# Dilated attention two heads at a time instead of one

## The chip, the cores and the metric

The kernel runs on one core of a Trainium2 chip. The metric is the device time of one execution in microseconds: the median of the runs of a kernel. For the kernel before it is 2862.99 us over three runs (2862.96 to 2863.93). A profiled execution, from which all rows below come, took 2860.81 us; the span from its first to its last instruction is 2858.7 us.

## The reference

A bidirectional encoder trunk: 1024 tokens of width 1024, two layers. Each layer projects the normalised input once and feeds four token mixers of width 256: A latent attention, B grouped-query attention, C dilated sliding-window attention, D windowed attention with a sink. Every mixer's output is gated, projected, merged with the others and added to the input. All arithmetic is fp32-like. The part that matters here is C:

```python
for gi, (w, r) in enumerate(DIL_PATTERNS):          # (128, 1), (512, 4), (2048, 16)
    o, lse = dilated_group(cq5[:, :, gi], ck5[:, :, gi], cv5[:, :, gi], r, w // (2 * r), dil_bias[gi])
    outs.append(o); lses.append(lse)
alpha = jax.nn.softmax(jnp.stack(lses, axis=0), axis=0)
y_c = jnp.sum(alpha[..., None] * jnp.stack(outs, axis=0), axis=0)
```

Each of the three groups has four heads of 64 channels. A group splits the sequence into r subsequences, and in each a token attends to the 64 positions on either side, with a position bias on the logits.

## The kernel before

Five engine programs are written out by hand and meet at semaphores. One loop over the two layers holds everything, so both layers run the same code. TensorE keeps fp32 precision by splitting an operand into a rounded high part and a rest and adding three products: `xh` by `wh`, `xl` by `wh`, `xh` by `wl`. A projection of 128 output channels over 512 tokens is therefore 24 products (`FILL_MMS`, 8 slices of the 1024 inputs in 3 forms), each 512 columns wide, into one PSUM bank. The kernel calls that a fill.

Mixer C is cut into six passes per layer: three dilation groups, by two pairs of heads. Group 0 has stride 1, group 1 stride 4, group 2 stride 8 (its dilation 16 is finished by a mask). A pass has 16 units, ordered tile by tile: unit 2i is the pair's first head in tile i of 128 tokens, unit 2i+1 its second head. A unit goes through these stages:

- TensorE, `logits` (lines 1006 and 1008): two 256-column products into PSUM bank 0 or 1.
- VectorE, `maxima` (line 1673): adds the bias, writes the logits to `prob` and their extreme to `cst`.
- ScalarE, `exps` (line 1363): the exponential with its sum.
- TensorE, `transposes` (line 1016): 1 or 2 pieces into PSUM bank 4 or 5; VectorE copies them to `ptsb` (line 1869).
- TensorE, `values` (line 1031): the value products, two instructions a piece; some pieces have 64 rows, at stride 4 one of the two, at stride 1 those of the first and last tile.
- ScalarE, `dilated_out` (line 1370): copies the output to `cst`; after a pair's second head it issues the store to `dil_out`.

The order of the work is a step loop, one unit per step in the kernel before. With the lags (2, 3, 4) TensorE's step s does the logits of unit s, the values of unit s-3, the transposes of unit s-2, and then, if the pass has any left, one group of up to four transposes of this pass's values (`value_transposes`, line 921; also through PSUM banks 4 and 5, emptied by ScalarE, line 1329). The last thing in a step is `PART` = 10 of the 144 products (line 900) that project keys, queries and values for the next pass: fills 0 and 1 are the keys, 2 and 3 the queries, 4 and 5 the values. The sixth pass does 8 products a step for the gate and for the keys of mixer D, and four tail steps do 4 each. Since 14 steps of 10 do 140 products, step 14 has 4 and step 15 none. Steps are counted from 0 in each pass.

PSUM has few banks to spare. From the second fill group of the mixer on, fills alternate between banks 2 and 3 (`fill_bank`), and before the first product of a fill TensorE waits in `wait_fill` until the fill two before has been emptied. ScalarE empties a key or query fill with two copies of 64 rows (`empty_fill`, line 1401), VectorE then subtracts them from the bank to get the rests (`stack_rests`, lines 1739 and 1742), and only then is the bank free. At strides 4 and 8 these four instructions read and write with a stride. A value fill is emptied by one ScalarE copy (line 1395). `emptied_in(j)` names the step in which ScalarE and VectorE empty fill j: the first one after the step that ends it, so 3, 5, 8, 10, 12 and 15. In its step, ScalarE's order is: exp, output copy, value group, fill. VectorE's is: maximum, copy of the transposed probabilities, fill.

The PSUM banks of transposes are handed out in the order in which `plan_units` asks for them (`tgroup`): bank 4 or 5 in turn, and `wait_tbank` makes TensorE wait until the group two before has been copied away.

Of the kernel before, what the change touches and what calls it, by code (L numbers as in the profile page):

```python
# [140 lines left out]
def build(nc, x, norm_g, w_in, q_norm_g, kv_norm_g, w_q_up, w_kv_up, gqa_q_g, gqa_k_g, win_sink,  # L141
          t5_table, w_branch, w_out, final_g, c_onehot, c_mask, c_rope_a, c_rope_b, c_ident,
          out):
    with ExitStack() as ctx:
# [244 lines left out]
        tiles = []  # L389
# [146 lines left out]

        def lags(u0):

            return (1, 2, 3) if units[u0]["ring"] == 2 else (2, 3, 4)

# [21 lines left out]
        def plan_units(u0, u1, y_by_tile, passes=()):  # L562
            y = []
            lt, lv, ly = lags(u0)
            for s in range(u0, u1 + ly):
                if u0 <= s - lt < u1:
                    u = units[s - lt]
                    for i in range(0, len(u["chunks"]), 4):
                        u["groups"].append((tgroup("dve"), u["chunks"][i:i + 4]))
                if passes:  # L570
                    p, i = divmod(s - u0, 16)
                    if p < len(passes) and i < len(passes[p]["v_groups"]):
                        passes[p]["v_groups"][i][0] = tgroup("act")
# [272 lines left out]
        def _(pe):  # L846
# [8 lines left out]
            with pe.Fori(0, DEPTH) as l:  # L855
# [256 lines left out]
                for b in branches:  # L1112
# [98 lines left out]
                    lt, lv, ly = lags(u0)  # L1211
                    keys_tile = branches[3]["passes"][0]["tiles"][:1]
                    if n >= 2:
                        for s in range(u0, u1 + ly):
                            k, i = divmod(s - u0, 16)
                            if s < u1:
                                if n == 2 and k and i == 0:
                                    wait_operands(b["passes"][k])
                                if s - 2 >= u0:

                                    pe.wait_ge(nm_set, s - 1)
                                logits(s)
                            if u0 <= s - lv < u1:
                                if n == 2 and (s - lv - u0) % 16 == 0:
                                    pe.wait_ge(t_freed_act, tgroups[b["passes"][(s - lv - u0) // 16]["v_groups"][-1][0]][1])
                                values(s - lv, u0)
                            if u0 <= s - lt < u1:
                                transposes(s - lt)
                            if n == 2 and s < u1:
                                if i < len(b["passes"][k]["v_groups"]):  # L1230
                                    value_transposes(b["passes"][k], i)
                                if k + 1 < len(b["passes"]):

                                    after = b["passes"][k + 1]
                                    fills_part(after["fill"], after["tiles"], PART * i, PART * (i + 1))
                                else:
                                    fills_part(b["gate_fill"], b["gate_tiles"] + keys_tile, GATE_PART * i, GATE_PART * (i + 1))
                            if n == 2 and s >= u1:
                                m = GATE_PART * 16 + TAIL_PART * (s - u1)
                                fills_part(b["gate_fill"], b["gate_tiles"] + keys_tile, m, m + TAIL_PART)  # L1240
# [73 lines left out]
        def _(act):  # L1314
# [7 lines left out]
            with act.Fori(0, DEPTH) as l:  # L1322
# [114 lines left out]
                for b in branches:  # L1437
# [71 lines left out]
                            if begun(s - 1):  # L1509
                                high_part(s - 1, 0)  # L1510
                    if n >= 2:
                        for s in range(u0, u1 + lv):
                            k, i = divmod(s - u0, 16)
                            after = b["passes"][k + 1] if n == 2 and k + 1 < len(b["passes"]) else None
                            if n == 2 and k == len(b["passes"]) - 1:
                                for j in range(2 * BC):
                                    if i == emptied_in(j, GATE_PART):
# [9 lines left out]
                            if n == 2 and s < u1 and i < len(b["passes"][k]["v_groups"]):  # L1527
                                empty_values(b["passes"][k], i, n)
                            if u0 <= s - lt < u1:
                                for g, chunks in units[s - lt]["groups"]:  # L1530
                                    if tgroups[g][0] == "act":
                                        if pg >= 2:
                                            act.wait_ge(pv_done, pg_unit[pg - 2] + 1)
                                        empty_group(g, ptsb[:, pg % 2, :], ps[:, 4 + g % 2, :])
                                    pg += 1
# [66 lines left out]
        def _(dve):  # L1602
# [10 lines left out]
            with dve.Fori(0, DEPTH) as l:  # L1613
# [148 lines left out]
                for b in branches:  # L1762
# [85 lines left out]
                        for f in range(b["passes"][0]["fill"], b["passes"][0]["fill_end"]):  # L1848
                            stack_rests(b["passes"][0], f)
                    if n >= 2:  # L1850
                        for s in range(u0, u1 + ly):
# [6 lines left out]
                            if u0 <= s - lt < u1:  # L1858
                                for g, chunks in units[s - lt]["groups"]:
                                    if tgroups[g][0] == "dve":  # L1860
                                        if pg >= 2:
                                            dve.wait_ge(pv_done, pg_unit[pg - 2] + 1)
                                        dve.wait_ge(t_ready, g + 1)
                                        i = 0
                                        while i < len(chunks):
                                            m, k = chunks[i][0], i
                                            while k < len(chunks) and chunks[k][0] == m:
                                                k += 1
                                            ins = dve.tensor_copy(ptsb[0:m, pg % 2, i * P:k * P],
                                                                  ps[0:m, 4 + g % 2, i * P:k * P])  # L1870
                                            i = k
                                        inc(ins, t_freed_dve)
                                    pg += 1
# [7 lines left out]
                            if n == 2 and k + 1 < len(b["passes"]):  # L1881
                                after = b["passes"][k + 1]
                                for j in range(2 * len(after["tiles"])):
                                    if i == emptied_in(j):
                                        stack_rests(after, after["fill"] + j)
                            if n == 2 and s >= u1 - 16:
                                for j in range(2 * BC):
                                    if s - (u1 - 16) == emptied_in(j, GATE_PART):
# [261 lines left out]
```

## Time and profile before

| | |
|---|---|
| median of 3 runs | 2862.99 us |
| profiled execution | 2860.81 us, span 2858.7 us |
| TensorE matmul | 2707.9 us busy (95% of the span), 13836 instructions |
| TensorE weight load | 2232.4 us (78%), beside the matmuls |
| VectorE | 1308.7 us (46%) |
| ScalarE | 1022.3 us (36%) |
| GpSimd | 731.0 us (26%) |
| chain of waits, by engine | PE 85%, DVE 8%, ACT 3%, issue 2% |
| chain of waits, line 900 | 22% |

PE is TensorE, PEld its weight loads, DVE VectorE, ACT ScalarE, POOL GpSimd. A matmul's row gives its start and its length, but matmuls overlap: what one costs is the distance from its start to the next one's. The chain of waits gives these distances directly. An arrow in a row names what ended the idle time before it. Line 900 is also used by other mixers, so stage by stage readings go by stretches of time.

### The profile page before, as it was taken

The numbers are of one execution on the slowest core, as the hardware profiler recorded it, in microseconds if no ns is written. First come the engines' busy times: TensorE is split into PE (matmuls) and PEld (weight loads), VectorE is DVE, ScalarE is ACT, GpSimd is POOL, SyncE is SP. The second block draws the span as 40 slices with busy tenths as digits, with TensorE's granted clock in tenths as the row PEclk, the third lists the DMA queues.
The fourth block names the chain that finished last, engine by engine and source line by source line (L and its number), as shares of the span: only waits on it lengthen the run. The fifth ranks groups of instructions, "written<-read, shape, count | busy, mean of one in ns | idle before, by whom it ended". The sixth has DMA issues, their size and how long they took to land.

```text
span 2858.7 us, 36929 instructions
## 1 busy us (share of the span) xinstructions
PE 2707.9 (95%) x13836; PEld 2232.4 (78%) x13836; DVE 1308.7 (46%) x2815; ACT 1022.3 (36%) x2085; POOL 731.0 (26%) x449
## 2 busy tenths in 40 slices
PE   7899999999999999999979999998999999999996
PEld 6677887878888878877776777877888888788875
DVE  3575366622343365523145734675234344555222
ACT  4364115511444525411135631174024444354012
POOL 2100331023333342222220014200343342322231
PEclk9999999999999999999989999999999999999998
DMA  7100111021111231112050002100211113211122
GB/s 242 30 1 10 49 40 28 1 59 45 41 44 40 67 94 35 32 47 96 23 186 16 1 19 56 41 12 1 67 46 41 45 41 106 54 29 38 44 97 80
DMA packets 203618, 146.00 MB, mean 51 GB/s; under 512 B 21112, under 2 KB 186616, under 8 KB 203400
## 3 DMA queue, kind: packets, MB, share of 16 engines
q1 hardware_dynamic: 189612, 137.08, 16.8%
q10 hardware_dynamic: 13824, 6.49, 0.8%
q8 instruction: 114, 1.87, 0.3%
q14 instruction: 68, 0.56, 0.1%
HBM read 124.44 MB, written 27.49 MB: 53 GB/s over the span
## 4 chain that ended last, share of the span: by engine, by line
PE 85%; DVE 8%; ACT 3%; issue 2%; DMA 1%; POOL 1%; SPq 0%; ACTq 0%; POOLq 0%; DVEq 0%; another core or an unknown queue 0%
PE ps L900 22%; PE ps L863 9%; PE ps L865 9%; PE ps L864 9%; PE ps L1006 5%; PE ps L1031 4%; PE ps L963 4%; PE ps L964 4%; PE ps L965 4%; PE ps L1079 3%; PE ps L1047 3%; PE ps L1016 2%; PE ps L1008 1%; DVE pt_slots L1831 1%; DVE nm L1667 1%
## 5 line engine op out<-in xcount | busy, mean ns | idle before, releaser
L2070 POOL CAST wh<-wraw 128x1024 fp32r<-128x1024 f32 (+2 forms) x162 | 179.1, 1105 | 2015.3 <-PE ps L865 810.7
L863 PE MATMUL ps<-xh,wh 128*128 128x512 f32 x1088 | 426.8, 392 | 2.2 <-ACT pt_split L1559 2.2
L2072 POOL TENSOR_TENSOR wl<-wraw,wh 128x1024 fp32r<-128x1024 f32 (+2 forms) x162 | 422.7, 2610 | 13.0
L865 PE MATMUL ps<-xh,wl 128*128 128x512 f32 x1088 | 423.9, 390 | 0.0
L864 PE MATMUL ps<-xl,wh 128*128 128x512 f32 x1088 | 423.5, 389 | 0.0
L900 PE MATMUL ps<-xh,wh 128*128 128x512 f32 x896 | 366.9, 409 | 3.2 <-ACT att L1385 1.2
L900 PE MATMUL ps<-xh,wl 128*128 128x512 f32 x896 | 357.6, 399 | 0.0
L900 PE MATMUL ps<-xl,wh 128*128 128x512 f32 x896 | 357.1, 399 | 0.0
L1414 ACT ACTIVATE gs<-ps 128x512 f32<-128x512 f32 x96 | 57.3, 599 | 515.7 <-PE ps L865 515.7
L863 PEld LDWEIGHTS ps<-xh,wh 128*128 128x128 f32 x1088 | 204.3, 188 | 44.1 <-ACT pt_split L1559 3.0
L865 PEld LDWEIGHTS ps<-xh,wl 128*128 128x128 f32 x1088 | 204.2, 188 | 43.0
L864 PEld LDWEIGHTS ps<-xl,wh 128*128 128x128 f32 x1088 | 204.4, 188 | 41.6
L963 PE MATMUL ps<-wh,xh 128*128 128x512 f32 (+1 forms) x512 | 199.1, 389 | 14.6 <-DVE xl L1748 10.1
L1831 DVE TENSOR_TENSOR pt_slots<-ps,pt_slots 128x512 fp32r<-128x512 f32 x256 | 171.9, 687 | 70.1 <-ACT pt_slots L1494 69.6
L1673 DVE CUSTOM_DVE_ANT_0 prob<-ps,biasb 128x256 f32<-128x256 f32 (+3 forms) x192 | 78.1, 407 | 271.4 <-PE ps L1008 270.2
L900 PEld LDWEIGHTS ps<-xh,wh 128*128 128x128 f32 x896 | 169.7, 189 | 35.9 <-issue 5.0
L964 PE MATMUL ps<-wl,xh 128*128 128x512 f32 (+1 forms) x512 | 196.8, 384 | 0.0
L965 PE MATMUL ps<-wh,xl 128*128 128x512 f32 (+1 forms) x512 | 196.5, 384 | 0.0
L900 PEld LDWEIGHTS ps<-xh,wl 128*128 128x128 f32 x896 | 169.4, 189 | 33.6
L900 PEld LDWEIGHTS ps<-xl,wh 128*128 128x128 f32 x896 | 169.7, 189 | 30.2 <-issue 1.0
L1363 ACT ACTIVATE prob<-prob,cst 128x192 f32<-128x192 f32 (+2 forms) x192 | 86.6, 451 | 286.5 <-DVE cst L1673 286.4
L1494 ACT ACTIVATE pt_slots<-ps 128x512 fp32r<-128x512 f32 x256 | 148.1, 597 | 82.1 <-PE ps L1047 76.5
(220 smaller groups left out, 4740.3 us busy)
## 6 DMA issues: line engine op xcount, KB each, us to landing
wraw<-in_w_in_dram SPq DMA_DIRECT2D x128, 512.0 KB, 3.9
xres<-acc SPq DMA_DIRECT2D x2, 4096.0 KB, 16.3
toep<-toep_row SPq DMA_DIRECT2D x32, 256.0 KB, 11.3
wraw<-in_w_branch_dram SPq DMA_DIRECT2D x64, 128.0 KB, 3.8
wraw<-in_w_out_dram SPq DMA_DIRECT2D x16, 512.0 KB, 3.7
acc<-xres SPq DMA_DIRECT2D x16, 512.0 KB, 7.4
dil_out<-cst ACTq DMA_DIRECT2D x96, 66.0 KB, 1.6
acc<-in_x_dram SPq DMA_DIRECT2D x8, 512.0 KB, 8.0
```

What stands on the lines that cost most here:

```text
L863: pe.matmul(dst, ah, bh, start=i == 0, stop=False)
L864: pe.matmul(dst, ah, bl, start=False, stop=False)
L865: last = pe.matmul(dst, al, bh, start=False, stop=i == len(ks) - 1)
L900: return pe.matmul(dst, w, x_part, start=m == 0, stop=m == 3 * len(ks) - 1)
L963: pe.matmul(dst, ah, bh, start=first, stop=False, skip_group_check=True)
L964: pe.matmul(dst, ah, bl, start=False, stop=False, skip_group_check=True)
L965: ins = pe.matmul(dst, al, bh, start=False, stop=last, skip_group_check=True)
L1006: ins = pe.matmul(dst, u["q"], u["k"][:, c:c + w], start=True, stop=rest is None)
L1494: inc(act.activation(pt_slots[:, x % SLOTS, 0, 4 * part:4 * part + 4, :], ps[:, 4 + g % 2, :].rearrange("p (j t) -> p j t", t=P), ACT.Copy ...
L1831: inc(dve.tensor_tensor(pt_slots[:, slot, 1, some, :], ps[:, 4 + g % 2, :].rearrange("p (j t) -> p j t", t=P), pt_slots[:, slot, 0, some, ...
L2070: inc(pool.tensor_copy(high, raw), w_hi)
L2072: ins = pool.tensor_tensor(rest, raw, high.bitcast(F32), ALU.subtract)
```

## The change

Mixer C is now walked in steps of two units, which are the two heads of one tile. TensorE's step does both logits, both values, both transposes, up to two value groups, and then twenty products (sixteen in the sixth pass, eight in each of two tail steps). The lags become (2, 4, 4). ScalarE does both exps, both output copies, up to two value groups, then the fills that are due; VectorE both maxima, the copies of both transposes, then the fills that are due. `due` replaces the test for a fill's step: a fill is emptied in the step pair that holds `emptied_in(j)`, rounded up to the even step (4, 6, 8, 10, 12, and 14 for the last). `plan_units` hands out the PSUM banks in the new order: two transposes, then the value groups. The other mixers' steps are as before.

```diff
         def lags(u0):
-            return (1, 2, 3) if units[u0]["ring"] == 2 else (2, 3, 4)
+            return (2, 4, 4) if units[u0]["who"] == "act" else (2, 3, 4)
+
+        def due(i, e, at_once):
+            return i - at_once < e <= i or i == 16 - at_once < e
...
         def plan_units(u0, u1, y_by_tile, passes=()):
...
-            for s in range(u0, u1 + ly):
-                if u0 <= s - lt < u1:
-                    u = units[s - lt]
-                    for i in range(0, len(u["chunks"]), 4):
-                        u["groups"].append((tgroup("dve"), u["chunks"][i:i + 4]))
+            at_once = 2 if passes else 1
+            for s in range(u0, u1 + ly, at_once):
+                for x in range(s, s + at_once):
+                    if u0 <= x - lt < u1:
+                        u = units[x - lt]
+                        for i in range(0, len(u["chunks"]), 4):
+                            u["groups"].append((tgroup("dve"), u["chunks"][i:i + 4]))
...
# TensorE
-                        for s in range(u0, u1 + ly):
+                        at_once = 2 if n == 2 else 1
+                        for s in range(u0, u1 + ly, at_once):
                             k, i = divmod(s - u0, 16)
+                            both = range(s, s + at_once)
                             if s < u1:
...
+                                for x in both:
+                                    if x - 2 >= u0:
+                                        pe.wait_ge(nm_set, x - 1)
+                                    logits(x)
+                            for x in both:
+                                if u0 <= x - lv < u1:
...
+                                    values(x - lv, u0)
+                            for x in both:
+                                if u0 <= x - lt < u1:
+                                    transposes(x - lt)
                             if n == 2 and s < u1:
-                                if i < len(b["passes"][k]["v_groups"]):
-                                    value_transposes(b["passes"][k], i)
+                                for v in range(i, i + 2):
+                                    if v < len(b["passes"][k]["v_groups"]):
+                                        value_transposes(b["passes"][k], v)
                                 if k + 1 < len(b["passes"]):
                                     after = b["passes"][k + 1]
-                                    fills_part(after["fill"], after["tiles"], PART * i, PART * (i + 1))
+                                    fills_part(after["fill"], after["tiles"], PART * i, PART * (i + 2))
...
# ScalarE
                             if s < u1:
-                                exps(s, u0)
+                                for x in both:
+                                    exps(x, u0)
                             if u0 <= s - lv and n == 2:
-                                dilated_out(s - lv)
+                                for x in both:
+                                    dilated_out(x - lv)
...
                             if after:
                                 for j in range(2 * len(after["tiles"])):
-                                    if i == emptied_in(j):
+                                    if due(i, emptied_in(j), at_once):
                                         empty_fill(after, j, n)
...
# VectorE
                             if s < u1:
-                                maxima(s, u0)
+                                for x in both:
+                                    maxima(x, u0)
...
-                                    if i == emptied_in(j):
+                                    if due(i, emptied_in(j), at_once):
                                         stack_rests(after, after["fill"] + j)
```

## Rows read from the trace of the kernel before

**Rows 1.** Busy time by stretch: PE, PEld, DVE, ACT, POOL, then clock, DMA
```profile
707.70:1001.50 293.80, 290.53 (x1593) 245.53 (x1594) 115.32 (x373) 133.72 (x369) 101.34 (x76) 1.00 0.19 49
579.00:588.00 9.00, 3.31 (x15) 2.25 (x13) 4.85 (x6) 4.37 (x5) 2.51 (x4) 0.99 0.03 2
588.00:591.00 3.00, 2.79 (x7) 1.92 (x7) 2.81 (x3) 0.00 (x0) 2.29 (x1) 0.50 0.79 212
```

**Rows 2.** Chain of waits, one step at stride 1: start, length, what
```profile
779.99 0.12 PE ps L1008
780.10 0.39 PE ps L1031 x4
780.50 0.23 PE ps L1016 x2
780.73 2.32 PE ps L900 x10
```

**Rows 3.** Timeline, pass 0, step 8: start, length, engine, line, operation
```profile
733.72 0.39 PE L1016 MATMUL ps<-ident,prob 128*128 128x128 f32 x2
734.00 0.51 ACT L1363 ACTIVATE prob<-prob,cst 128x256 f32<-128x256 f32 x1 [2.46 <-DVE cst L1673]
734.22 0.42 DVE L1869 COPY ptsb<-ps 128x256 f32<-128x256 f32 x1 [0.26 <-PE ps L1016]
...
735.11 1.21 ACT L1401 ACTIVATE yl<-ps 64x512 fp32r<-64x512 f32 x2 [0.40 <-ACT cst L1370]
...
735.73 1.39 DVE L1739 SCALAR_TENSOR_TENSOR yl<-ps,yl 64x512 fp32r<-64x512 f32 x2 [1.09 <-ACT yl L1401]
```

**Rows 4.** Timeline, pass 1 (stride 1), from step 8 to product 96
```profile
782.88 0.28 PE L1006 MATMUL ps<-bk_stack,yl 128*128 128x256 f32 x1
...
784.89 2.40 ACT L1401 ACTIVATE yh<-ps 64x512 fp32r<-64x512 f32 x2 [0.40 <-ACT cst L1370]
...
786.02 2.39 DVE L1739 SCALAR_TENSOR_TENSOR yh<-ps,yh 64x512 fp32r<-64x512 f32 x2 [1.59 <-ACT yh L1401]
...
788.55 0.48 PE L900 MATMUL ps<-xh,wh 128*128 128x512 f32 x1
...
788.87 0.40 PE L900 MATMUL ps<-xl,wh 128*128 128x512 f32 x1
```

**Rows 5.** Timeline, pass 2 (stride 4), step 8
```profile
834.19 0.28 PE L1006 MATMUL ps<-gs_split,yh 128*128 128x256 f32 x1
...
836.08 2.28 ACT L1401 ACTIVATE yl<-ps 64x512 fp32r<-64x512 f32 x2 [0.40 <-ACT cst L1370]
...
837.21 2.26 DVE L1739 SCALAR_TENSOR_TENSOR yl<-ps,yl 64x512 fp32r<-64x512 f32 x2 [1.09 <-ACT yl L1401]
...
837.67 0.28 PE L1006 MATMUL ps<-att_split,yh 128*128 128x256 f32 x1
```

**Rows 6.** Timeline, pass 4 (stride 8), from step 8 to product 96
```profile
937.31 0.28 PE L1006 MATMUL ps<-gs_split,yh 128*128 128x256 f32 x1
...
938.08 0.40 ACT L1363 ACTIVATE prob<-prob,cst 128x128 f32<-128x128 f32 x1 [2.21 <-DVE cst L1673]
...
939.08 2.47 ACT L1401 ACTIVATE yl<-ps 64x512 fp32r<-64x512 f32 x2 [0.40 <-ACT cst L1370]
...
940.13 0.28 PE L1006 MATMUL ps<-att_split,yh 128*128 128x256 f32 x1
...
942.78 0.47 PE L900 MATMUL ps<-xh,wh 128*128 128x512 f32 x1 [0.57 <-DVE yl L1739]
```

**Rows 7.** Timeline, pass 4, step 3: a strided key fill
```profile
924.48 2.18 ACT L1401 ACTIVATE bk_stack<-ps 64x512 fp32r<-64x512 f32 x2
...
925.58 2.18 DVE L1742 TENSOR_TENSOR bk_stack<-ps,bk_stack 64x512 fp32r<-64x512 f32 x2 [1.30 <-ACT bk_stack L1401]
```

**Rows 8.** Timeline, first step of pass 1: first logits, value transposes
```profile
754.69 0.36 PE L1006 MATMUL ps<-bk_stack,yl 128*128 128x256 f32 x1
...
756.30 0.60 PE L921 MATMUL ps<-ident,prob 128*128 128x128 f32 x4
```

More of the change, by code:

```diff
@@ L564, in plan_units @@
             lt, lv, ly = lags(u0)
-            for s in range(u0, u1 + ly):
-                if u0 <= s - lt < u1:
-                    u = units[s - lt]
-                    for i in range(0, len(u["chunks"]), 4):
-                        u["groups"].append((tgroup("dve"), u["chunks"][i:i + 4]))
[L570 to L573, printed above, removed]
+            at_once = 2 if passes else 1
[5 more added lines that the diff above has]
+                            u["groups"].append((tgroup("dve"), u["chunks"][i:i + 4]))
+                p, i = divmod(s - u0, 16)
+                for v in range(i, i + at_once):
+                    if passes and p < len(passes) and v < len(passes[p]["v_groups"]):
+                        passes[p]["v_groups"][v][0] = tgroup("act")
                 if y_by_tile and u0 <= s - ly < u1 and units[s - ly]["head"] == HEADS - 1:
@@ L1218, in _ @@
                                     wait_operands(b["passes"][k])
[L1219 to L1226, printed above, removed]
@@ L1227, in _ @@
-                            if u0 <= s - lt < u1:
-                                transposes(s - lt)
+                                for x in both:
[4 more added lines that the diff above has]
+                                if u0 <= x - lv < u1:
+                                    if n == 2 and (x - lv - u0) % 16 == 0:
+                                        pe.wait_ge(t_freed_act, tgroups[b["passes"][(x - lv - u0) // 16]["v_groups"][-1][0]][1])
+                                    values(x - lv, u0)
@@ L1232, in _ @@
                                 if k + 1 < len(b["passes"]):
                                     after = b["passes"][k + 1]
[L1235 removed]
+                                    fills_part(after["fill"], after["tiles"], PART * i, PART * (i + 2))
                                 else:
[L1237 removed]
+                                    fills_part(b["gate_fill"], b["gate_tiles"] + keys_tile, GATE_PART * i, GATE_PART * (i + 2))
@@ L1238, in _ @@
                             if n == 2 and s >= u1:
                                 m = GATE_PART * 16 + TAIL_PART * (s - u1)
-                                fills_part(b["gate_fill"], b["gate_tiles"] + keys_tile, m, m + TAIL_PART)
+                                fills_part(b["gate_fill"], b["gate_tiles"] + keys_tile, m, m + 2 * TAIL_PART)
                             if n == 3 and s < u1:
@@ L1511, in _ @@
                     if n >= 2:
-                        for s in range(u0, u1 + lv):
+                        at_once = 2 if n == 2 else 1
+                        for s in range(u0, u1 + lv, at_once):
                             k, i = divmod(s - u0, 16)
+                            both = range(s, s + at_once)
                             after = b["passes"][k + 1] if n == 2 and k + 1 < len(b["passes"]) else None
@@ L1516, in _ @@
                                 for j in range(2 * BC):
-                                    if i == emptied_in(j, GATE_PART):
+                                    if due(i, emptied_in(j, GATE_PART), at_once):
                                         silu_sigmoid(b, j)
@@ L1523, in _ @@
                             if s < u1:
-                                exps(s, u0)
+                                for x in both:
+                                    exps(x, u0)
                             if u0 <= s - lv and n == 2:
-                                dilated_out(s - lv)
[L1527 to L1535, printed above, removed]
+                                for x in both:
+                                    dilated_out(x - lv)
+                            for v in range(i, i + at_once):
+                                if n == 2 and s < u1 and v < len(b["passes"][k]["v_groups"]):
+                                    empty_values(b["passes"][k], v, n)
                             if after:
                                 for j in range(2 * len(after["tiles"])):
-                                    if i == emptied_in(j):
+                                    if due(i, emptied_in(j), at_once):
                                         empty_fill(after, j, n)
@@ L1850, in _ @@
                     if n >= 2:
-                        for s in range(u0, u1 + ly):
+                        at_once = 2 if n == 2 else 1
+                        for s in range(u0, u1 + ly, at_once):
+                            both = range(s, s + at_once)
                             if n == 2 and s < u1 and (s - u0) % 32 == 0:
@@ L1854, in _ @@
                             if s < u1:
-                                maxima(s, u0)
+                                for x in both:
+                                    maxima(x, u0)
                             if u0 <= s - lv < u1 and n != 2:
                                 outputs(s - lv)
-                            if u0 <= s - lt < u1:
-                                for g, chunks in units[s - lt]["groups"]:
+                            for x in both:
+                                for g, chunks in units[x - lt]["groups"] if u0 <= x - lt < u1 else []:
                                     if tgroups[g][0] == "dve":
@@ L1887, in _ @@
                                 for j in range(2 * BC):
-                                    if s - (u1 - 16) == emptied_in(j, GATE_PART):
+                                    if due(s - (u1 - 16), emptied_in(j, GATE_PART), at_once):
                                         silu(b, j)
```

## The prediction

> **What bounds the kernel now.** I read the table of stretches first. In the first layer's dilated stage (707.7 to 1001.5 us; the second layer runs the same loop body, so whatever happens here counts twice) TensorE is busy for 290.5 of 293.8 us at a granted clock of 1.00, that is 2.4 GHz, while VectorE and ScalarE are busy for 115 and 134 us [rows 1]. TensorE sets the end, and the other two engines matter only where it has to wait for them. The chain of waits says what a step is made of: 0.12 us for each of two logit products, 0.39 for four value products, 0.23 for two transposes, and 2.32 for ten 512-column products, 0.232 each [rows 2]. Together 3.18 us, with hardly a gap. So two questions decide the change: does TensorE issue anything less or faster, and what does it wait for in the new order?
>
> **What TensorE issues.** Nothing is removed. A step of two heads holds four logit products (0.48), eight value products (0.78), four transposes (0.46) and twenty products (4.64): 6.36 us, twice 3.18 [rows 2]. Half of the changes from short to long work go away, and the first product after short work does take 0.32 from start to start where the next come at 0.232 [rows 4, 2]. But these 0.09 us are part of the transposes' 0.23 in the chain: it is a weight load that the short instruction before it cannot cover, and in the new order the second unit's first transpose has that same place. I take the gain as zero. The other end: if all 48 dropped changes of a layer save 0.09, it is 4.3 us a layer, 8.6 in all; I keep that for the range.
>
> **What TensorE waits for: PSUM banks of the next pass's products.** A fill is 24 products into one bank; in passes 1 to 5 the fills alternate between two banks, so fill j may begin only when fill j-2 has been emptied (`wait_fill`). For keys and queries this means two ScalarE copies and two VectorE subtractions. Product 48 waits for fill 0, product 72 for fill 1, product 96 for fill 2, product 120 for fill 3.
>
> Before, fill 0 is complete in step 2 (steps counted from 0 in each pass), is emptied in step 3 (`emptied_in`), and is needed eight products into step 4: one whole step lies between the start of the emptying step and the step of need. Now `due` rounds the emptying step up to an even one: fills 0, 1, 2, 3 are emptied in steps 4, 6, 8, 10. And with twenty products per step, product 48 is the 9th of step 4, product 72 the 13th of step 6, product 96 the 17th of step 8. In these three the emptying and the need fall in the *same* step. ScalarE's order in that step is both exps, both output copies, then the fill. This is a race whose two sides I can read.
>
> *When is the bank free?* From the step's first logit product to ScalarE's fill copies, before: 2.01 us in a stride-1 pass [rows 4], 1.89 at stride 4 [rows 5], 1.77 at stride 8 [rows 6]; these are steps that also issue the store of the outputs, as every new step does. To this the change adds a second exp (0.51 at stride 1 [rows 3], 0.40 at stride 8 [rows 6], 0.46 taken between) and a second output copy (between 0 and the 0.60 that a copy and its store leave between exp and fill [rows 3]; I take 0.10, since it brings no second store). So the fill copies start at 2.62, 2.45 and 2.27. From there to the end of VectorE's second subtraction is 2.01 where the next pass has stride 1 [rows 3], and TensorE resumes 0.14 after it [rows 4]: 2.15. Strided key fills need 3.28 + 0.14 = 3.42 [rows 7], query fills 3.66, 3.53 and 3.70 [rows 4, 5, 6].
> Bank free, after the step's start: pass 0 4.77; pass 1 6.04 for keys, 6.28 for queries; passes 2 and 3 5.87 and 5.98; pass 4 5.69 and 5.97.
>
> *When does TensorE want it?* The short part of a pair is 1.72 at stride 1 [rows 2], 2 x (3.48 - 2.32) = 2.32 at stride 4 [rows 5], 2 x (2.82 - 2.32) = 1.00 at stride 8 [rows 6]. Step 4 of a stride-1 pass multiplies the first tile, whose 64-row pieces cost what they cost at stride 4, 0.30 per unit more: 0.6. The 9th, 13th and 17th products come 1.86, 2.78 and 3.71 later. So: passes 0 and 1 4.18, 4.50, 5.43; passes 2 and 3 4.18, 5.10, 6.03; pass 4 2.86, 3.78, 4.71.
>
> *The difference, plus the 0.09 of a first product:* pass 0 0.68 + 0.36 + 0 = 1.0; pass 1 1.95 + 1.63 + 0.94 = 4.5; passes 2 and 3 1.78 + 0.86 + 0 = 2.6 each; pass 4 2.92 + 2.00 + 1.35 = 6.3. Together 17.1 us a layer. Product 120 now opens step 12, a step and more after its fill's emptying step began: no wait. The gate fills of pass 5 come at 16 a step and are emptied a step ahead: none.
> The same arithmetic on the kernel before finds its two waits: product 96 of pass 1 wanted at 782.88 + 3.18 + 0.86 + 1.39 = 788.31 and issued at 788.55 [rows 4], and of pass 4 wanted at 940.13 + 0.50 + 1.39 = 942.02 and issued at 942.78 [rows 6]. With the 0.09 these are 0.33 and 0.85, which the new waits replace: 17.1 - 1.2 = 15.9 a layer, 31.8 in two.
>
> **Transposes of the values.** They share two PSUM banks with the probabilities. In the new order (two transposes, then one or two value groups) the first value group needs the bank that the first transpose has just filled. VectorE's copy starts 0.50 after the transposes and lasts 0.42 [rows 3]; with 0.14 to resume and the transposes at 2 x 0.63 = 1.26, TensorE could go on at 2.32 where it is ready at 1.72: 0.6. This happens in the first step of five passes and the second step of four: 5.4 us a layer. Before, the first step of those five passes loses about as much for another reason (it follows two steps with few products): value transposes at 1.61 after the step's start where 0.86 would do [rows 8], 0.75 in this one, taken for all five: 3.8. The new first step waits less there. Net 1.6 a layer, 3.3 in all; the ends are -7.5 (no new waits) and +11 (the old ones stay).
>
> **What moves without a price.** ScalarE and VectorE do the same instructions, and a step of two heads leaves them idle more than half the time [rows 1]. Score maxima find a free slot: the store of the pair four earlier was issued two steps before. POOL's weight splits and SP's loads follow fills that keep their order. The tail runs 2 x 8 instead of 4 x 4 products, with eight behind the last value product as before.
>
> **Sum.** 31.8 + 3.3 = 35.1 us on the profiled execution's 2860.8 gives 2895.9; the median of the runs lies 2.2 above that execution: 2898.
>
> The clock speaks against the change, too. Within the 9 us from 579, TensorE was busy for 3.3 us at a mean clock of 0.99, and in the 3 us after that the clock was 0.50, which is 1.2 GHz [rows 1]. The Trainium skill (TensorE: Matmul & The Clock Gate, "Why this matters for your kernels") says that idle gaps between bursts of matmuls in mid-kernel bring the throttled clock back. By that rule the new waits would be charged twice; by the row a pause can also pass without it, so I count nothing and make it a rival.
>
> **Rivals.** A: *the waits are shorter than I add up*, because ScalarE's second exp and output copy cost the fill nothing: up to 0.6 less in each of the 12 waits of a layer, 7.0, so 14 in two: 2884. For it: ScalarE idles 2.2 to 2.5 us before an exp today [rows 3, 6], and the bank's time is pieced together from steps of one head; against: those idle stretches end with the step's own maximum, and the second exp starts behind the first.
> B, the other side: *faster*. If ScalarE gets to the fills before the exps of the step (its copies would have to begin 0.8 us after the step's start, not 2.3 to 2.6), no wait for a bank remains, the old 1.2 a layer go away too, and halved changes of work give 8.6: 2863 - 2.4 - 8.6 + 3 = 2855. Against it: the fills stand behind the exps in the code.
> C: *the clock falls after the longer pauses*: six a layer above 1.6 us, each followed by 3 us at half the clock, which loses 1.5: 12 x 1.5 = 18, so 2916.
> D: the waits are there, and the saved changes of work plus vanished waits balance them: within 0.2%, 2863.
>
> **How the numbers follow.** Forecast 0.70, A 0.13, C 0.08, B 0.05, D 0.04. The range goes from A less 2 us of the saved changes, 2882, to C, 2916. A difference of 0.2% (5.7 us) is about what a measurement tells from none: slower 0.91, same 0.04, faster 0.05.
>
> **What would show it.** Right: TensorE waiting for VectorE's subtractions (lines of `stack_rests`) at the 9th product of step 4 and the 13th of step 6 in passes 0 to 4 and at the 17th of step 8 in passes 1 and 4, longest (2.9) in pass 4; waits of 0.6 before value transposes; a stage about 17.5 us longer in each layer; sums of short and long work unchanged. Wrong: no such waits, a 512-column product slower or faster than 0.232 over the stage, or clock stretches of 0.50 in it.

## The result and the profile after

The changed kernel takes 2903.5 us (median of 4 runs, 2902.8 to 2909.0), the kernel before on the same chip 2863.5 (4 runs): 1.0143 times as long, with a 95% interval of 1.0125 to 1.016. It is 40 us slower; forecast were 35, in a range that held it. The profiled execution of the changed kernel took 2908.98 us, span 2906.9, so the rows below come from its longest run, 5.5 us above the median.

First the table of stretches, for the dilated stage of either layer (columns as in [rows 1]):

```profile
707.70:1023.20 315.50, 294.51 (x1593) 246.43 (x1594) 108.80 (x372) 132.21 (x369) 101.56 (x76) 1.00 0.18 45
2146.60:2463.60 317.00, 295.97 (x1593) 247.48 (x1594) 108.86 (x372) 132.38 (x369) 101.51 (x76) 0.99 0.17 45
```

The first layer's stage holds the same 1593 products as before and is 21.7 us longer, yet TensorE is busy for only 4.0 us more, at the edges of the pauses, where a product counts with its full 0.39 to 0.47 us and not with the 0.232 to the next one's start. 21.0 us of the stage are now idle, against 3.3 [rows 1]. So the time went into waiting. In the second layer the stage took 23.1 us more than before (from its first logit product to the last product of its tail 316.9 us, before 293.8). The stretches outside these two hold the same work. Between the two executions they differ by 0.2 us ahead of the first stage, by -1.4 right behind it, where a wait of 1.1 for VectorE is gone, by 5.4 in the rest up to the second stage, and by -0.9 behind that.

What it waits for, from 700 to 1030 us (engine, its line, the engine, buffer and line waited for; total us, times, longest):

```profile
PE ps L906 <- DVE bk_stack L1752: 7.8, 6, 2.5
PE ps L906 <- DVE att_split L1752: 6.1, 4, 1.8
PE ps L927 <- DVE ptsb L1882: 4.3, 9, 0.6
PE ps L906 <- DVE yl L1749: 1.4, 2, 1.2
PE ps L906 <- DVE yh L1749: 1.1, 2, 0.9
PE ps L1012 <- ACT prob L1407: 0.8, 1, 0.8
```

Lines 1749 and 1752 are the two subtractions of `stack_rests`, the last step of emptying a PSUM bank; 906 is the product that wants the bank. There are 14 such waits in the layer, and nine at the transposes of the values (927). Before, the same list had, for this stage:

```profile
PE ps L1031 <- DVE ptsb L1869: 2.4, 6, 0.5
...
PE ps L1006 <- ACT prob L1395: 0.8, 1, 0.8
PE ps L900 <- DVE yl L1739: 0.6, 1, 0.6
...
```

These are the value products, the first logit product of the stage (the last row above), and a product of a fill; one group of value transposes waited 0.2.

One step of two heads at stride 1, from the chain of waits, against [rows 2]:

```profile
741.33 0.12 PE ps L1012
...
741.80 0.84 PE ps L1037 x8
742.64 0.45 PE ps L1022 x4
743.08 4.56 PE ps L906 x20
747.64 0.12 PE ps L1012
```

It is 6.31 us from logits to logits, where two steps before took 6.34. Twenty products take 4.56 where twice ten took 4.64, but the eight value products take 0.84 where twice four took 0.78. Halving the changes of work gave 0.03 in such a step; at stride 8 a step of two heads without a wait is 0 to 0.04 longer than two of one.

Now a wait. Pass 1, step 8, which empties fill 2 and needs its bank for product 96, on ScalarE:

```profile
789.88 0.51 ACT L1375 ACTIVATE prob<-prob,cst 128x256 f32<-128x256 f32 x1 [4.01 <-DVE cst L1683]
...
790.38 0.49 ACT L1375 ACTIVATE prob<-prob,cst 128x256 f32<-128x256 f32 x1
...
791.00 0.34 ACT L1382 ACTIVATE cst<-ps 128x64 f32<-128x64 f32 x2
791.37 0.33 ACTq L1392 DMA_DIRECT2D dil_out<-cst  x1
791.74 2.45 ACT L1413 ACTIVATE yh<-ps 64x512 fp32r<-64x512 f32 x2 [0.40 <-ACT cst L1382]
```

and the same step on TensorE, from its first logit product to product 96:

```profile
788.98 0.28 PE L1012 MATMUL ps<-bk_stack,yl 128*128 128x256 f32 x1
...
794.16 0.39 PE L906 MATMUL ps<-xh,wl 128*128 128x512 f32 x1
795.40 0.47 PE L906 MATMUL ps<-xh,wh 128*128 128x512 f32 x1 [0.85 <-DVE yh L1749]
```

Two exps, two output copies and a store stand in front of the fill, in the forecast order. The fill copies start 2.76 after the step's start (forecast 2.62), and from there to product 96 it is 3.66, to the hundredth as in [rows 4]. TensorE waits 1.1 us where 0.94 were forecast.

Pass 2, step 8 (stride 4, [rows 5]), where no wait was forecast for product 96, on ScalarE:

```profile
845.56 0.45 ACT L1375 ACTIVATE prob<-prob,cst 128x192 f32<-128x192 f32 x1 [3.97 <-DVE cst L1683]
846.01 0.44 ACT L1375 ACTIVATE prob<-prob,cst 128x192 f32<-128x192 f32 x1
...
846.57 0.50 ACT L1382 ACTIVATE cst<-ps 128x64 f32<-128x64 f32 x2
...
847.47 2.45 ACT L1413 ACTIVATE yl<-ps 64x512 fp32r<-64x512 f32 x2 [0.40 <-ACT cst L1382]
```

and on TensorE:

```profile
844.72 0.28 PE L1012 MATMUL ps<-gs_split,yh 128*128 128x256 f32 x1
...
845.28 1.52 PE L1037 MATMUL ps<-rows_buf,ptsb 64*128 64x64 f32 x8
...
851.17 0.47 PE L906 MATMUL ps<-xh,wh 128*128 128x512 f32 x1 [0.28 <-DVE yl L1749]
```

The value products with their 64-row pieces run until 846.80. The second output copy starts only behind the second head's, at 846.84, so the pair of copies takes 0.50, and the fill starts 2.75 after the step's start, not 2.45. From there to product 96 it is 3.70, where [rows 5] have 3.53. Together that makes product 96 late by 0.5.

The longest wait, pass 4, step 4, once more in the second layer, on TensorE:

```profile
2384.22 0.39 PE L906 MATMUL ps<-xh,wl 128*128 128x512 f32 x1
2387.12 0.77 PE L906 MATMUL ps<-xh,wh 128*128 128x512 f32 x1 [2.52 <-DVE bk_stack L1752]
2387.69 0.63 PE L906 MATMUL ps<-xl,wh 128*128 128x512 f32 x1
2388.11 0.63 PE L906 MATMUL ps<-xh,wl 128*128 128x512 f32 x1
```

and the stretch behind the pause in the table of stretches:

```profile
2387.10:2390.30 3.20, 3.18 (x8) 2.52 (x9) 0.00 (x0) 0.00 (x0) 3.07 (x3) 0.50 0.22 34
```

After the pause the products come 0.43 apart instead of 0.232, at a granted clock of 0.50, which is 1.2 GHz: about 1.6 us for eight of them. The same pause in the first layer (2.5 us idle before 948.21) was followed by products at 0.232.

### The profile page after: what moved, and what is told of

It is laid out like the page before. It is cut to its first block, busy times and chain, and to the rows that moved or that the text cites. A ratio compares the mean times of both kernels' runs of the same rounds, so it can differ in the third digit from the quotient of the medians.

```text
span 2906.9 us, 36929 instructions
## 1 busy us (share of the span) xinstructions
PE 2722.4 (94%) x13836; PEld 2238.4 (77%) x13836; DVE 1294.5 (45%) x2815; ACT 1020.3 (35%) x2085; POOL 730.3 (25%) x449
## 3 DMA queue, kind: packets, MB, share of 16 engines
q1 hardware_dynamic: 189612, 137.08, 16.4%
## 4 chain that ended last, share of the span: by engine, by line
PE 81%; DVE 8%; ACT 5%; issue 2%; POOL 1%; DMA 1%; SPq 0%; ACTq 0%; POOLq 0%; DVEq 0%; another core or an unknown queue 0%
PE ps L906 20%; PE ps L869 9%; PE ps L871 9%; PE ps L870 9%; PE ps L1012 5%; PE ps L969 4%; PE ps L970 4%; PE ps L971 4%; PE ps L1037 4%; PE ps L1085 3%; PE ps L1053 3%; DVE pt_slots L1841 2%; PE ps L1022 1%; PE ps L1014 1%; DVE nm L1677 1%
```

## The experiments

All edits are to the walk of the dilated stage. Each ratio is to runs of the kernel before on the same chip: medians 2864.4 (19 runs, for e1 to e4), 2863.9 (15, for e5 to e7) and 2861.6 (17, for e8 and e3_again).

| kernel | heads a step | what differs | us | against before |
|---|---|---|---|---|
| the change | 2 | | 2903.5 | 1.0143 (1.0125 to 1.016) |
| e1 | 2 | fills emptied at the head of the step | 2868.9 | 1.0016 (1.0006 to 1.0026) |
| e2 | 2 | value groups between the products | 2898.2 | 1.0113 (1.0096 to 1.013) |
| e3 | 2 | both | 2856.1 | 0.9972 (0.9963 to 0.9982) |
| e3_again | 2 | the same kernel as e3 | 2854.9 | 0.9967 (0.9954 to 0.9979) |
| e4 | 2 | all fills ahead of the output copies | 2897.8 | 1.0114 (1.0095 to 1.0134) |
| e5 | 2 | so, but fill 5 left at the end | 2892.6 | 1.0094 (1.0079 to 1.0109) |
| e6 | 1 | before, fills 0 and 1 emptied a step later | 2899.8 | 1.0133 (1.0117 to 1.0148) |
| e7 | 1 | before, fills at the head of the step | 2867.5 | 1.0013 (1.0004 to 1.0022) |
| e8 | 1 | before, value groups between the products | 2861.9 | 0.9999 (0.999 to 1.0007) |

**e1_fills_first: take the race away.**

```diff
 # ScalarE, and in the same way VectorE with stack_rests ahead of maxima
+                            if after:
+                                for j in range(2 * len(after["tiles"])):
+                                    if due(i, emptied_in(j), at_once) and emptied_in(j) <= i:
+                                        empty_fill(after, j, n)
                             if s < u1:
                                 for x in both:
                                     exps(x, u0)
...
-                                    if due(i, emptied_in(j), at_once):
+                                    if due(i, emptied_in(j), at_once) and emptied_in(j) > i:
                                         empty_fill(after, j, n)
```

> The changed kernel with one difference: ScalarE and VectorE empty the fills that are due at the head of their step, before the exps and the maxima, instead of at its end. TensorE's order is untouched. Theory (the time is TensorE waiting for PSUM banks that are emptied in the step that needs them): the fill copies then run in the idle time at the end of the step before, all 14 waits of a layer go away (20.1 us a layer by the changed kernel's profile), 2903.5 - 40 = 2863, and the trace shows no wait of TensorE for the subtractions. Rival 1 (pairs of heads and bursts of twenty products cost by themselves, by longer ways through ScalarE and VectorE): no gain, about 2903, or slower because the exps now come later. Rival 2 (the clock falls after pauses and that is a good part of the loss): less than half of the 40 us comes back through the waits, and clock stretches of 0.50 remain in the stage.

Measured: 2868.9. (Fill 5 stays at the end of step 14.) TensorE's waits from 700 to 1030 us, without those of the next mixer:

```profile
PE ps L927 <- DVE ptsb L1892: 4.4, 9, 0.6
PE ps L1012 <- ACT prob L1407: 0.8, 1, 0.8
...
```

Every bank wait is gone, and with them about 35 of the 40 us: they make the change slow. What stays against the kernel before is 4.5 us, and the nine waits at the transposes of the values are still there. The expected 2863 was 6 us short. The stage is 1.7 us longer a layer than before: the waits alone (-1.2 and +1.6) give 0.4, the other steps add 0.9 and the tail of the stage 0.3. Between the two profiled executions, of this kernel and of the change, the stages differ by 41.4 us in all, 1.6 of it the half clock; the medians differ by less, as the change's execution lies 5.5 us above its median.

**e2_values_midway: take the value transposes out of the wait.**

```diff
+                                for half in range(2):
...
+                                        fills_part(after["fill"], after["tiles"], PART * (i + half), PART * (i + half + 1))
...
+                                    for v in range(i, i + 2) if half == 0 else []:
+                                        if v < len(b["passes"][k]["v_groups"]):
+                                            value_transposes(b["passes"][k], v)
```

> The changed kernel with one difference: TensorE does the groups of value transposes between the tenth and the eleventh product of the step, not right behind the transposes of the probabilities. The order of the PSUM banks is the same. Theory (each first value group waits 0.6 us for VectorE's copy of the transpose just made, nine times a layer): 2903.5 - 10.8 = about 2893, the waits for banks of fills stay as long as they were. Rival 1 (pairs cost by themselves): about 2903. A second rival: the value groups delay the pass's first values or the next fills, and it is slower than 2904.

Measured: 2898.2. The waits at the transposes are gone, and the bank waits are those of the change:

```profile
PE ps L906 <- DVE bk_stack L1754: 7.8, 6, 2.5
PE ps L906 <- DVE att_split L1754: 5.9, 4, 1.8
PE ps L906 <- DVE yl L1751: 1.5, 2, 1.2
PE ps L906 <- DVE yh L1751: 1.1, 2, 0.8
...
```

The stage is 17.3 and 16.9 us longer than before (the change: 21.7 and 23.1). In both layers the wait of pass 4, step 4 was followed by products at half the clock, some 1.6 us each, where the change has this in the second layer alone. With that the stages of the two profiled executions still differ by 10.6 us, as expected (10.8). The medians differ by 5.3 only; no profile shows where the other runs of the change were shorter, so that gap stays open.

**e3_both and e3_again: no waits at all.** The two edits above together.

> Both differences together: fills emptied at the head of the step, value transposes midway. Theory: both kinds of waits go away, 2903.5 - 40 - 11 = 2852, which is 11 us less than the kernel before, because that one still loses time at the start of each pass. Rival 1: about 2903. If the two only hide one another's waits: about 2863.

> e3_both once more, on the same chip as e8_one_head_values_midway and in five rounds: 2856 +- 3, 0.2 to 0.4% below the kernel before, if the first result was no accident of its chip.

Measured: 2856.1, and 2854.9 on another occasion: 0.28 and 0.33% below the kernel before, the fastest version of this study, 3 to 4 us above the theory's 2852. The stage of the first execution:

```profile
707.70:997.50 289.80, 289.02 (x1590) 246.68 (x1589) 107.56 (x370) 130.62 (x366) 102.40 (x76) 1.00 0.19 49
```

289.8 us where the kernel before has 293.8, and 0.8 us idle where that has 3.3 [rows 1]; the second layer's stage is 4.2 us shorter. Step by step against the kernel before, the first steps of passes 1 to 5 are 4.2 us shorter in all and the two old bank waits (1.1) are gone; the other steps add 0.9 and the tail of the stage 0.3.

**e4_fills_before_outputs: only the output copies out of the way.**

```diff
                             if s < u1:
                                 for x in both:
                                     exps(x, u0)
+                            if after:
+                                for j in range(2 * len(after["tiles"])):
+                                    if due(i, emptied_in(j), at_once):
+                                        empty_fill(after, j, n)
                             if u0 <= s - lv and n == 2:
                                 for x in both:
                                     dilated_out(x - lv)
```

> The changed kernel with one difference on ScalarE alone: the fills that are due come right behind the two exps, before the two output copies and the store, instead of after them. Theory: by the changed kernel's trace the fill copies start 0.86, 1.01 and 0.84 us sooner (strides 1, 4, 8), each wait shrinks by that or to nothing, 11.5 us a layer: 2903.5 - 23 = 2880. Rival 1: about 2903. Rival 2 (clock): between, with the waits shorter but the clock stretches unchanged.

Measured: 2897.8, a miss. The bank waits shrink (16.4 us in the list of the change, 7.9 here), but a new one comes up:

```profile
PE ps L906 <- DVE bk_stack L1752: 4.4, 5, 1.8
PE ps L927 <- DVE ptsb L1882: 4.3, 9, 0.6
PE ps L906 <- DVE att_split L1752: 3.1, 4, 1.2
PE ps L1037 <- ACT cst L1382: 1.7, 5, 0.3
...
PE ps L906 <- DVE yl L1749: 0.4, 1, 0.4
```

Line 1037, the value products, now wait for output copies, once at the head of each of five passes. Fill 5 is complete only with the fourth product of step 14, and ScalarE now holds step 14's output copies back behind it.

**e5_fill5_left: the same without that mistake.** As in e1, `emptied_in(j) <= i` goes with the early place and `emptied_in(j) > i` with the late one.

> The changed kernel with fills 0 to 4 emptied on ScalarE between the exps and the output copies, as in e4_fills_before_outputs, but fill 5 left at the end of step 14, where the changed kernel has it. If e4's shortfall is fill 5 in front of step 14's output copies (the value products of each next pass's first step came 0.5 us later, five times a layer), those waits go and the time is e4's 2897.8 less 2 x 5 x 0.5 = 5: 2893, with the first step of a pass back at 7.8 to 8.6 us. Rival: the first step is longer for another reason (the copies of step 0 itself), and the time stays at 2898. Either way the bank waits should be e4's, about 0.8 shorter each than in the changed kernel, since the two output copies with their wait for the value products are what stood in front of the fill.

Measured: 2892.6. The bank waits are those of e4, and the new wait is gone:

```profile
PE ps L906 <- DVE bk_stack L1756: 4.4, 5, 1.8
PE ps L927 <- DVE ptsb L1886: 4.4, 9, 0.6
PE ps L906 <- DVE att_split L1756: 3.3, 4, 1.2
...
```

The first steps of the passes are back at the change's length. The stage is 9.1 us shorter than the change's in the first layer and 10.4 in the second, 1.6 of these being the half clock there: about 9 a layer is what the two output copies and the store in front of the fills cost, where e4 had expected 11.5. The medians differ by 10.9 us only: the profiled execution of the change is 5.5 us above its median, and outside the stages that of e5 is 3.6 longer than that of the change.

**e6_late_one_head: the race without pairs.**

```diff
 # the kernel before, ScalarE and VectorE
-                                    if i == emptied_in(j):
+                                    if i == min(emptied_in(j) + emptied_in(j) % 2, 15):
```

> The kernel before, one head a step with ten products, in which only the emptying of fills 0 and 1 is put off by one step, to the even steps 4 and 6 that the change uses (fills 2, 3, 4 and 5 stay in 8, 10, 12 and 15). My theory is a race of emptying against need, in which pairing has no part of its own: fill copies start 2.01, 1.89 and 1.77 after the step's start, bank free 4.16 in pass 0, 5.43 in pass 1, 5.31 in passes 2 and 3, 5.19 in pass 4; product 48 is wanted 3.02 after the start of step 4 (2.36 in pass 4), product 72 at 4.50, 5.10 or 3.78 after the start of step 6. Waits with the 0.09: 1.2 + 2.5 + 2 x 2.4 + 2.9 for fill 0 and 0 + 1.0 + 2 x 0.3 + 1.5 for fill 1, 14.5 a layer: 2864 + 29 = 2893. Rival: the waits belong to steps of two heads (their double load on ScalarE), and one head a step hides a step's delay: 2864 to 2870.

Measured: 2899.8. One head a step does not hide the delay:

```profile
PE ps L900 <- DVE bk_stack L1742: 6.8, 4, 2.6
PE ps L900 <- DVE att_split L1742: 5.0, 3, 2.2
PE ps L1031 <- DVE ptsb L1869: 2.4, 6, 0.5
...
```

By the distance from one step's logits to the next step's, the waits for fill 0 cost 1.23, 2.43, 2.31 (pass 3) and 2.83 (pass 4) where 1.2, 2.5, 2.4 and 2.9 were expected, and those for fill 1 0, 0.99, 0.36, 0.35 and 1.44 against 0, 1.0, 0.3, 0.3 and 1.5. Pass 2 shows 5.34 for fill 0, of which 3 us are products at a granted clock of 0.50 behind the wait; the second layer has two such stretches, shorter ones. They cost some 3 us a layer in the profiled execution, about 6 of the 6.8 us that the expected 2893 lacks.

**e7_one_head_fills_first: the cure without pairs.** The fills of the kernel before at the head of their step, ahead of `exps` and `maxima`.

> The kernel before, one head a step, with the fills emptied at the head of their step on ScalarE and VectorE, before exp and maximum. It takes away the two bank waits of before and nothing else: 0.33 + 0.85 a layer, 2864.4 - 2.4 = 2862. Set against e3_both (2856, steps of two heads without a wait) it says what pairing gives by itself: by my theory nothing in the issue of the work, so that the rest of e3's gain is the wait that opens each pass of the kernel before (2.4 to 3.8 a layer), still there here. Rival: fills at the head of the step are what gains in e3, and this kernel reaches 2856 too; or fill copies in front of the exp delay the transposes two steps on, and it is slower than before, 2868.

Measured: 2867.5, not faster: as the second rival has it, though on VectorE rather than ScalarE. The bank waits of before are gone, but the value products now wait for `ptsb` eleven times, 4.3 us in all, where before it was six times and 2.4:

```profile
PE ps L1031 <- DVE ptsb L1875: 4.3, 11, 0.6
```

VectorE in pass 1, from the step that empties fill 1:

```profile
775.32 1.10 DVE L1742 TENSOR_TENSOR att_split<-ps,att_split 64x512 fp32r<-64x512 f32 x1
776.45 0.42 DVE L1673 CUSTOM_DVE_ANT_0 prob<-ps,biasb 128x256 f32<-128x256 f32 x1
...
776.80 0.42 DVE L1875 COPY ptsb<-ps 128x256 f32<-128x256 f32 x1
```

and TensorE's value products in the step that began at 776.49:

```profile
777.37 0.63 PE L1031 MATMUL ps<-att,ptsb 128*128 128x64 f32 x4 [0.48 <-DVE ptsb L1875]
```

The logits of the step before were issued by 773.43; their maximum starts at 776.45, behind the subtractions, and the copy of that step's transposes comes behind it. In steps of one head the next step wants that copy at once. In steps of two, with lags of (2, 4, 4), the values come a whole step of 6 us later, and e1 shows no such wait.

**e8_one_head_values_midway: the other half of e3 without pairs.**

```diff
 # the kernel before, TensorE
+                                for half in range(2):
...
+                                        fills_part(after["fill"], after["tiles"], PART * i + 5 * half, PART * i + 5 * half + 5)
...
+                                    if half == 0 and i < len(b["passes"][k]["v_groups"]):
+                                        value_transposes(b["passes"][k], i)
```

> The kernel before, one head a step, with each value group moved from ahead of the step's products to the middle of them (five products, or four in the sixth pass, stand ahead of it). Is what e3_both gains over the kernel before to be had without steps of two heads? My theory: no. The wait that opens a pass before stands at the value products (line 1031), not at the value transposes, because the step ahead of it has no products to cover the copies; nothing of that moves: stage and time as before, 2863 to 2865. Rival: the place of the value groups alone makes the gain (it was worth 5.9 a layer in steps of two heads): 2864 - 8 to 12, so 2852 to 2856.

Measured: 2861.9, the same as before. The wait that opens a pass is still there:

```profile
PE ps L1031 <- DVE ptsb L1871: 2.4, 6, 0.5
...
```

Neither half of e3 gains anything in steps of one head (both at once were not run there). The pairs take nothing off the work; with their lags of (2, 4, 4) they put a whole step between the copy of the transposes and its use, and that pays only where the fills and the value groups are out of the way. Steps of one head with a longer lag of the values were not run, so that the gain of e3 needs the pairs, and not the lag alone, is not shown.

## Why the prediction was right

**What bounds.** Right. Of the 21.7 us of the first layer's stage 17.7 are idle time of TensorE and the rest lies at the edges of its pauses; ScalarE and VectorE are no busier than before.

**Issue: gain taken as zero.** Right, and the bound of 8.6 us was never near. A step of two heads is 0.03 shorter than two steps at stride 1, 0.03 shorter to 0.02 longer at stride 4, 0 to 0.04 longer at stride 8. With a bank wait or without, the stage gains nothing from fewer changes of work; e1, which realises what rival B asked for, is 5 us slower than before and not 8 faster. That e3's 2856 is near rival B's 2855 is an accident: e3 gained it in the first steps of the passes, not by fewer changes of work.

**Bank waits: right in mechanism and in order, short in size and by two places (product 96 in passes 2 and 3).** Measured as what a step with a wait is longer than a like step without one: pass 0 0.83 and 0.54; pass 1 2.06, 1.73 and 1.11; pass 2 2.03, 1.25 and 0.50; pass 3 1.99, 1.34 and 0.49; pass 4 2.79, 2.04 and 1.42. The sum is 20.1 a layer where 17.1 were forecast (19.9 by the distance of the two products less 0.232, with the 0.09). The mis-sized term is the second output copy, taken at 0.10 out of bounds of 0 to 0.60. From the end of the second exp to the fill it is 0.87 in the shown step of pass 1 and 1.02 in that of pass 2, so it added 0.27 and 0.42 to the 0.60 of one head. It made the fill start 0.14 later than forecast in pass 1 and 0.30 in pass 2, where it waits for the 64-row value products. Passes 2 and 3 carry 2.3 of the missing 3.0 us, 1.0 of it in the third waits, forecast at zero with a margin of 0.05: a margin smaller than the uncertainty of its terms is no zero. From the fill's start to the waiting product, step 8 took 3.66, 3.70 and 3.66 in passes 1, 2 and 4, where 3.66, 3.53 and 3.70 were forecast; why it is 0.17 longer in pass 2 is not shown.

**Before's own waits.** They were replaced, as forecast: 18.9 more a layer, 37.8 in two.

**Value transposes.** Right: nine waits, 0.6 the longest. Counted by steps, the first steps of passes 1 to 5 are 0.8 us shorter in all and the second steps of passes 0 to 4 2.4 longer, so 1.6 a layer, as forecast. (The longer lag also moves value products: out of the second step of pass 0, whose wait they hide in this count, and into that of pass 4, which has no wait. The two nearly cancel.)

**The sum.** 37.8 + 3.3 = 41 by these measured terms; the medians say 40, the two profiled stages 44.8, of which 1.6 is the half clock and 2 are small change (0.1 at the end of a pass, 0.3 in the tail of a stage) whose cause is not shown. Why the medians are below the profiled stages is not shown either.

**Rival A** (the second exp and output copy cost the fill nothing) falls with the start of the fills: 2.76 and 2.75 after the step's start in the steps shown, where a step of one head had 2.01 and 1.89. With e5, the output copies and the store in front of the fills cost about 9 us a layer. **Rival C** happened in part: of twelve pauses above 1.6 us in the profiled execution one was followed by half the clock, worth 1.6 us and not 18. The prediction had named such a stretch as a sign of being wrong; it is there, in the second layer alone. The Trainium skill (TensorE: Matmul & The Clock Gate, "Why this matters for your kernels") warns of idle gaps in mid-kernel that are longer than any pause here; so by that page the waits would not have been charged twice, as the prediction has it, and the section below shows six shorter pauses that were followed by half the clock all the same. **Rival D** would have needed a saving of work that isn't there.

## What to carry to other kernels

Where steps are merged, list for every buffer the step that frees it and the step that needs it, in the new numbering: a free and a need that fall in one step are a race, and its price can be read beforehand from the instructions that stand ahead of the freeing one. What a step frees for others goes to its head, on each engine of the chain, unless something on that engine is wanted sooner (e7), and never ahead of what it must itself wait for (fill 5 in e4). Merging as such gained nothing in issue here; its worth was the slack that it puts, with the lags that go with it, between a producer and its consumer, and it showed only when the waits were gone.

## What the runs showed of the hardware

The same pause was followed by half the clock in one place and not in another, and its length did not decide. Over all profiled executions, pauses of TensorE above 1.6 us in the two dilated stages (from one product's start to the next less 0.232), and the stretches at a clock of 0.50 that followed:

| kernel | pauses | followed by half clock |
|---|---|---|
| the change | 12, 1.6 to 2.7 us | 1 (after 2.67) |
| e2 | 12, 1.6 to 2.7 us | 2 (after 2.67 and 2.68) |
| e4, e5 | 2 each, 1.96 us | 0 |
| e6 | 8, 2.2 to 2.8 us | 3 (after 2.24, 2.24 and 2.22; not after 2.75 and 2.76) |
| before, e1, e3 (twice), e7, e8 | none | 0, and no half clock in these stages |

Such a stretch cost 1.5 to 3 us, about as much as the pause itself. With the clock aside, a stage repeats closely: the two executions of e3's kernel agree in every step of the first layer's stage to 0.01 us.
